# W_o of the first 1024 rows among the dense heads' groups, and position factors of two of five near groups on VectorE

**Profile.** One profiled execution on the slowest core, in us unless ns is written; L12 is line 12 of the kernel. 1 busy time (PEld: TensorE's weight loads), 2 busy tenths in 40 slices (PEclk: granted clock), 3 DMA queues, 4 the chain that ended last, 5 costly groups with the idle time before them and its releaser, 6 DMA issues.

```text
span 1424.3 us, 26200 instructions; the slowest of 8 cores (1413.5 to 1424.3 us)
## 1 busy us (share of the span) xinstructions
PE 1227.8 (86%) x8730; PEld 638.2 (45%) x8888; DVE 492.5 (35%) x916; ACT 737.2 (52%) x1341; POOL 244.8 (17%) x294
## 2 busy tenths in 40 slices
PE   2878888888987767999787787898999999999998
PEld 1344444444443444444454554454444444444443
DVE  6535445445543333442111111364312411411420
ACT  3545645655555977777799999533301301310310
POOL 4152151151160301254220000032000000000000
PEclk9998999999998999999999999999999999999999
DMA  9973973864669840343699314289611011002001
GB/s 196 175 116 87 153 102 96 156 94 109 75 82 158 255 94 24 106 137 105 133 147 178 86 44 132 88 231 232 101 60 60 0 45 74 1 30 89 1 30 59
DMA packets 106755, 147.54 MB, mean 104 GB/s; under 512 B 35389, under 2 KB 79421, under 8 KB 105856
## 3 DMA queue, kind: packets, MB, share of 16 engines
q1 hardware_dynamic: 77296, 104.90, 32.9%
q0 software_dynamic: 29328, 40.96, 16.3%
HBM read 126.00 MB, written 45.89 MB: 121 GB/s over the span
## 4 chain that ended last, share of the span: by engine, by line
PE 67%; ACT 14%; issue 7%; DVE 4%; SPq 3%; DMA 2%; POOL 1%; ACTq 0%; DVEq 0%; another core or an unknown queue 0%; POOLq 0%
PE pp L974 16%; PE pp L984 15%; ACT arena L1113 9%; PE pp L884 5%; PE pp L954 4%; PE pp L735 4%; PE pp L721 4%; PE pp L897 3%; PE pp L743 3%; PE pp L857 2%; PE pp L807 2%; PE pp L862 2%; PE pp L925 2%; PE pp L702 1%; PE pp L710 1%
## 5 line engine op out<-in xcount | busy, mean ns | idle before, releaser
L1113 ACT ACTIVATE arena<-pp,arena 128x1024 bf16<-128x1024 f32 (+7 forms) x384 | 294.3, 924 | 22.1 <-PE pp L884 14.6
L1139 ACT ACTIVATE arena<-pp 128x512 f32<-128x512 f32 x128 | 76.4, 597 | 316.1 <-PE pp L974 314.4
L974 PE MATMUL pp<-arena 128*128 128x512 bf16 x1003 | 223.1, 382 | 1.1
L984 PE MATMUL pp<-arena 128*128 128x512 bf16 x1004 | 220.6, 379 | 1.1
L884 PE MATMUL pp<-arena 128*128 128x512 bf16 (+3 forms) x587 | 170.9, 355 | 53.8 <-ACT arena L1113 37.9
L974 PEld LDWEIGHTS pp<-arena 128*128 128x128 bf16 x1024 | 100.8, 98 | 122.5 <-issue 3.3
L984 PEld LDWEIGHTS pp<-arena 128*128 128x128 bf16 x1024 | 100.2, 98 | 120.8
L925 PE MATMUL pp<-arena 128*128 128x65 bf16 x2176 | 132.7, 196 | 19.1 <-DVE arena L1370 6.3
L925 PEld LDWEIGHTS pp<-arena 128*128 128x128 bf16 x2176 | 114.6, 99 | 73.1 <-issue 23.4
L1411 DVE TENSOR_TENSOR arena<-arena 128x512 bf16<-128x512 f32 x128 | 88.7, 693 | 137.3 <-ACT arena L1139 137.3
L721 PE MATMUL pp<-arena 128*128 128x512 bf16 x368 | 92.5, 395 | 13.6 <-DVE arena L1243 6.3
(11 more groups left out here) (159 smaller groups left out, 1470.1 us busy)
## 6 DMA issues: line engine op xcount, KB each, us to landing
arena<-xr SPq DMA_DIRECT2D x48, 512.0 KB, 9.2
arena<-w_ff POOLq DMA_DIRECT2D x16, 1024.0 KB, 26.2
h_d<-arena SPq DMA_DIRECT2D x16, 512.0 KB, 8.9
arena<-h_d SPq DMA_DIRECT2D x16, 512.0 KB, 3.6
out<-arena SPq DMA_DIRECT2D x16, 512.0 KB, 2.6
vf_d<-arena SPq DMA_DIRECT2D x128, 32.5 KB
va_d<-arena SPq DMA_DIRECT2D x8, 520.0 KB
vb_d<-arena SPq DMA_DIRECT2D x8, 520.0 KB, 15.8
```

The costliest lines, as they stand in the source:

```text
L974: mm = e.matmul(ps[b], lhsT=W13[:, kk, f * 128:(f + 1) * 128], rhs=hnT4[:, c, kk, :], start=(kk == 0), stop=(kk == 7))
L984: mm = e.matmul(ps[b], lhsT=hid3[:, f, j * 128:(j + 1) * 128], rhs=w2_rows(f)[:, half * 512:(half + 1) * 512], start=(f == 0), stop=(f == 31))
L1113: e.activation(out=pf[:, i0 * 128:1024], in_=pairs[p][:, i0 * 128:1024], func=AF.Exp, scale=rkB3[:, n, h:h + 1]).then_inc(e_done, 1)
L1139: e.activation(out=rl[n % 2], in_=ps[b], func=AF.Relu).then_inc(free[b], 1)
```

**Timings so far.**

| what | value |
|---|---|
| time, median of 3 runs | 1427.16 us (1425.64 to 1431.77) |
| time of the profiled execution | 1425.9 us |
| its span, slowest core (core 4) | 1424.3 us |
| spans of the 8 cores | 1413.5 to 1424.3 us |
| TensorE / ScalarE / VectorE / GpSimd busy | 86% / 52% / 35% / 17% |

**Task.**

```python
xn = rms_norm(x, norm_mix_g)
proj = xn @ w_in                       # [qA|kA|vA|c_q|c_kv|k_rope]
# 8 heads A: three branches (window, dilation) (128,1), (512,4), (2048,16)
#   logits = q.k * scale + bias(distance), softmax; branches weighted by their sums
out_a = dilated_attention(qa, ka, va, rel_bias)
# 8 heads B: low-rank queries and keys, rotary part, dense causal softmax
out_b = causal_block_attention(qb, kb, vb)
h = x + concat([out_a, out_b]) @ w_o
hn = rms_norm(h, norm_ffn_g)
out = h + square(relu(hn @ w_ff1)) @ w_ff2   # w_ff1 1024x4096, w_ff2 4096x1024
```

**Modification.** The first 8 of the 16 row blocks go through W_o, sum, norm and transposes while the last dense heads run: one W_o matmul in each of 16 successive groups of every 26, from group 36 of that stretch on. They use pair 3 of the PSUM banks, and the dense groups of the second half use pairs 0 and 1 only. For these rows VectorE takes the sum of squares instead of ScalarE, and the finished attention output of those heads is turned back on pair 3. Of the later rows, 7 of 8 matmuls of the first two blocks are issued ahead of the last turn-back. In two of the five near groups of each tile (slots 7 and 8) the bias matmul is dropped: ScalarE takes the exponential of the bias table once for each pair of heads, and VectorE multiplies the exponentials by it. The input rows for W_o and both halves of w_o are loaded earlier, and the loads of w_ff2 are placed otherwise.

```diff
+EARLY = 8
+EARLY_AT, EARLY_STEP = 36, 26
 def order_attention(O, tiles, lag):
-    def turn_back(end):
+    def turn_back(end, M):
         t = O.nth("tq")
+        if M:
+            O.add("tq", t, 3, last_use.get(3))
+            last_use[3] = ("t", t + 1)
+            O.later(1 if end else 2, lambda: O.add("tc", t, 3))
+            return
...
+    def mixed_rows(i, at):
+        half, f = at // 8, at % 8
+        if f == 0:
+            b = 6 + half
+            u = O.use(b)
+            bank[i, half] = (b, u)
+            ready = last_use.get(3) if half == 0 or i == 0 else None
+            if half:
+                last_use[3] = ("w", bank[i, 0][1] + 1)
+            ready_of[i, half] = ready
+        b, u = bank[i, half]
+        O.add("wm", i, half, f, b, u, ready_of[i, half])
+        if f == 7:
+            O.add("we", i, half, b, u)
+            if half:
+                O.add("hy", i)
+                O.later(2, lambda: O.add("hl", i))
+                O.later(3, lambda: O.add("hr", i))
+    def rows_back(i):
+        u = O.use(6)
+        O.add("htr", i, 6, u, last_use.get(3))
+        last_use[3] = ("w", u + 1)
...
-        banks = SPB if kind == "b" else SPA
+        banks = SPB if kind == "b" and not M else SPA
...
+            if kind == "n" and unit[1] >= 7:
+                O.add("mn", k, load, unit, O.nth("mn"))
         if k >= lag:
             value(k - lag)
+        i, at = divmod(k - second - EARLY_AT, EARLY_STEP)
+        if k < len(groups) and 0 <= i < EARLY:
+            if at < 16:
+                mixed_rows(i, at)
+            elif at == 18 and (k - second - lag) // 64 > turned - 4:
+                turn_back(False, 1)
+                turned += 1
+            elif at == 24:
+                rows_back(i)
...
-bring(("b", 15, 1), ("lx",))
+bring(("b", 9, 1), ("lx",))
...
 def order_ffn(O):
-    for i in range(16 + 3):
+    begun = {}
+    for i in range(EARLY, EARLY + 2):
+        for half in range(2):
+            begun[i, half] = O.ring("wo", PB)
+            O.add("wo", i, half, *begun[i, half], 0, 7)
+    O.settle()
+    for i in range(EARLY, 16 + 3):
...
# TensorE, near group
-                        for hd in range(2):
+                        for hd in range(2 if slot < 7 else 0):
                             e.matmul(..., lhsT=ident, rhs=P["TT3"][...], start=True, stop=False)
...
-                                              start=False, stop=n == parts[-1][0])
+                                              start=slot >= 7 and n == parts[0][0], stop=n == parts[-1][0])
# ScalarE
+                if t[0] == "te":
+                    odd = PA[pair % 2]["TT3"][:, :, 896:1536]
+                    e.activation(out=odd, in_=odd, func=AF.Exp, scale=SCALE_A).then_inc(te_done, 1)
+            if t[0] == "hl":
+                q.wait_ge(h_ss, i + 1)
+                e.activation(out=ln, in_=ss, func=AF.Ln, scale=1.0 / 1024.0, bias=EPS).then_inc(h_ln, 1)
+            elif t[0] == "hr":
+                q.wait_ge(h_ln, i + 1)
+                e.activation(out=rs, in_=ln, func=AF.Exp, scale=-0.5).then_inc(h_rs, 1)
# VectorE
+                elif k == "mn":
+                    q.wait_ge(e_done, g + 1)
+                    q.wait_ge(te_done, load + 1)
+                    e.tensor_tensor(out=pv, in0=pv, in1=PA[load % 2]["TT3"][:, :, (slot + first_i) * 128:(slot + 4) * 128],
+                                    op=ALU.mult).then_inc(mn_done, 1)
+            if k == "hy":
+                e.tensor_tensor(out=hsq, in0=wt[i % 6], in1=wt[i % 6], op=ALU.mult).then_inc(h_sq, 1)
+                q.wait_ge(h_sq, i + 1)
+                e.tensor_reduce(out=small[:, 4 * (i % 2):4 * (i % 2) + 1], in_=hsq, axis=AXX, op=ALU.add).then_inc(h_ss, 1)
```

More of the change, by code:

```diff
@@ L326, in turn_back @@
         O.later(1 if end else 2, lambda: O.add("tc", t, p))
+    def mixed_rows(i, at):
[20 more added lines that the diff above has]
+        last_use[3] = ("w", u + 1)
+    bank, ready_of = {}, {}
     def score(k):
@@ L331, in score @@
             for what in before.get((kind, load, M), ()):
-                if what[0][0] == "l":
+                if what[0][0] == "l" or what[0] == "te":
                     O.later(6, lambda what=what: O.add(*what))
@@ L356, in value @@
             end = k == len(groups) - 1
-            if h % 2:
-                O.later(1 if end else 3, lambda: turn_back(end))
+            if h % 2 and not M:
+                O.later(3, lambda: turn_back(False, 0))
+            elif end:
+                O.later(2, lambda: turn_back(True, 1))
         elif last and kind == "f":
@@ L366, in value @@
             O.later(14, lambda: O.add("fm", d, M, h))
+    second = next(k for k in range(len(groups)) if groups[k][0] == "b" and groups[k][2])
+    turned = 4
     score(0)
@@ L412 @@
         bring(("n", _p, 1 + _k), ("tp", _p + 1, _k))
+for _p, _tile in enumerate([("b", 7, 0), ("f", 0, 1), ("n", 1, 0), ("n", 2, 0)]):
+    bring(_tile, ("te", _p))
 for _h in range(8):
@@ L419, in order_ffn @@
 def order_ffn(O):
-    for i in range(16 + 3):
+    begun = {}
[5 more added lines that the diff above has]
+    for i in range(EARLY, 16 + 3):
         if i < 16:
             for half in range(2):
-                b, u = O.ring("wo", PB)
-                O.add("wo", i, half, b, u)
+                if (i, half) in begun:
+                    O.add("wo", i, half, *begun[i, half], 7, 8)
+                else:
+                    O.add("wo", i, half, *O.ring("wo", PB), 0, 8)
             O.add("hx", i)
-        if i >= 3:
+        if i >= EARLY + 3:
             b, u = O.ring("T", TB)
-            O.add("htr", i - 3, b, u)
+            O.add("htr", i - 3, b, u, None)
         O.turn()
-        if i in (5, 9, 13):
-            O.add("w2", i // 4 - 1)
+        if i in (9, 11, 13):
+            O.add("w2", (i - 9) // 2)
     for g in range(3, 8):
@@ L515, in build_program @@
         rb_in, oh_in, eb_done = sem("rb_in"), sem("oh_in"), sem("eb_done")
-        ust_out, tt_dve, tt_act = [sem(f"ust_out{i}") for i in range(2)], sem("tt_dve"), sem("tt_act")
+        ust_out, h_sq, te_done = [sem(f"ust_out{i}") for i in range(2)], sem("h_sq"), sem("te_done")
         prep, trig_done, tab_done = sem("prep"), sem("trig_done"), sem("tab_done")
@@ L528, in build_program @@
         va_one, vb_one = sem("va_one"), sem("vb_one")
-        cq_sq, cqs_done, rq_ln, rq_done = sem("cq_sq"), sem("cqs_done"), sem("rq_ln"), sem("rq_done")
+        cq_sq, cqs_done, mn_done, rq_done = sem("cq_sq"), sem("cqs_done"), sem("mn_done"), sem("rq_done")
         q_sq, q_tmp, q_rope, q_red, q_ln, q_rs, q_n, qb_out = (sem(n) for n in (
@@ L644, in build_program @@
                     Q=KV[i]["Q"] if i < 2 else Qx[i - 2]) for i in range(4)]
+        osb = [A.f32(1024, parts=65) for _ in range(NOSB)]
         pb3 = [r3(A.b16(1024), 512) for _ in range(6)]
-        osb = [A.f32(1024, parts=65) for _ in range(NOSB)]
         obq3 = [r3(A.b16(1024), 128) for _ in range(2)]
@@ L678, in build_program @@
         wt = [late[:, i * 1024:(i + 1) * 1024] for i in range(6)]
+        xs_e = [W2b3[:, i, :] for i in range(2)]
+        hsq = W2b3[:, 2:4, :].rearrange("p a b -> p (a b)").bitcast(F32)
         A.top = base
@@ L826, in pair_ready @@
             if ready:
-                q.wait_ge({"e": e_done, "o": oc_done, "q": oq_done, "t": tq_done}[ready[0]], ready[1])
+                q.wait_ge({"e": e_done, "o": oc_done, "q": oq_done, "t": tq_done, "w": free[6]}[ready[0]], ready[1])
         def head_buf(load):
@@ L894, in pe_a @@
                         q.wait_ge(lv_in[load % 2], 32 * (load // 2 + 1))
+                        if unit[1] >= 7:
+                            q.wait_ge(mn_done, near_mask[g] + 1)
                         for n, i0, i1 in unit[2]:
@@ L936, in pe_a @@
                     mm.then_inc(tq_full, 1)
+                elif k == "wm":
+                    _, i, half, f, b, u, ready = t
+                    if f == 0:
+                        q.wait_ge(fm_done, 2 * (n_div - 2))
+                        q.wait_ge(tq_done, 4)
+                        q.wait_ge(wo_in, 32)
+                        q.wait_ge(free[b], u)
+                        pair_ready(q, ready)
+                    mixed = (mixA3 if f < 4 else mixB3)[:, f % 4, i * 128:(i + 1) * 128]
+                    mm = e.matmul(ps[b], lhsT=mixed, rhs=Wo3[:, f, half * 512:(half + 1) * 512],
+                                  start=(f == 0), stop=(f == 7))
+                    if f == 7:
+                        mm.then_inc(full[b], 1)
                 else:
@@ L941, in w2_rows, with xs_of @@
             return W2a3[:, f, :] if f < 8 else W2b3[:, f - 8, :] if f < 24 else W2c3[:, f - 24, :]
+        def xs_of(i):
+            return (xs_e if i < EARLY else xs_c)[i % 2]
         def pe_c(q, e, t):
@@ L945, in pe_c @@
             if k == "wo":
-                _, i, half, b, u = t
+                _, i, half, b, u, f0, f1 = t
                 q.wait_ge(e_done, n_groups)
                 q.wait_ge(fm_done, 2 * n_div)
```

(89 more changed lines are left out.)

**Effect.** The edit cost 1.5% of the run time.

| what | before | after |
|---|---|---|
| time, median | 1428.07 us (1425.64 to 1431.77, 4 runs) | 1450.03 us (lowest 1449.69, 4 runs) |
| ratio after / before | | 1.015, 95% interval 1.0119 to 1.0181 |
| spans of the 8 cores | 1413.5 to 1424.3 us | 1435.3 to 1448.5 us |
| mean granted TensorE clock of the cores | 0.971 to 0.980 | 0.957 to 0.965 |

The change makes the kernel 22 us slower. A program on all 8 cores has now and then a slower execution, in which the cores of one die show a lower granted clock (one of the four after, at 1545.67 us); the ratios compare the others. The granted clock is the share of TensorE's full clock, 2.4 GHz, that the profile shows as let through.

A forecast was written before the change was run, and what follows sets the result against it. ScalarE was taken to bound the second half of the dense heads, TensorE the work behind them and the near groups. 1427 - 33 (W_o, transposes) + 20 (given back) - 3 (near groups) = 1411 us, range 1400 to 1426.

The forecast's parts named there:

- Half of W_o and its transposes leave the path: Behind the dense heads, where TensorE alone sets the pace: 28.4 + 5.0 = 33 us of TensorE work go.
- Sixteen small Ln and Exp steps: Last dense heads, on ScalarE: 0.2 us each plus their hand-overs, 5 us added.
- VectorE's sums and two pairs of banks: Last dense heads: late scores matmuls no longer absorbed, and VectorE's sums between the masks, 9 us added.
- W_o's matmul makes a full group 1.09 us on TensorE: Last dense heads: against 1.01 us, about 80 of 128 such slots lose 0.08 us, 6 us added.
- the gaps in TensorE: Second half of the dense heads: about 35 us free in 180, to take the 33 us of TensorE work.
- The near groups gain 3 us: Near groups, held by TensorE: 64 bias matmuls go, ScalarE becomes the limit after about half, 3 us gained.
- The second feed-forward weights keep their slack: Weight loads of the feed-forward part: fetched earlier with the stage, slack before first use kept.
- The strongest way to the other side: Two pairs make each of 256 dense groups wait 0.16 us: 41 against 36 us, about 1432 us.
- the slower side: Whole kernel: slower by over 0.5%, chance 0.11.

**Why the prediction was wrong.**

The forecast was a gain of 16 us, 1411 us; the kernel lost 22 us, 1450.03 against 1428.07 us. Below, an early row is one of the 8 row blocks whose W_o, sum and norm run among the last dense heads, and "the stretch" is the time of those heads, the median of the 8 cores: 220.3 us before, 279.5 us after. The main cause is one placement: the Ln of each early row stands in ScalarE's queue only two groups behind VectorE's sum of squares, and ScalarE, which sets the pace there, stands still 3.9 us at each of the eight, 31.4 us in all. With Ln and Exp four groups later ("Ln late" below) and nothing else changed, the last dense heads took 247.2 us instead of 279.5 us and the kernel 1415.45 us instead of 1450.03 us, 8.1 us less than the kernel before beside it (1423.56 us). With Ln and Exp where the change has them, but VectorE's sums over 64 of the 1024 columns, the waits were 15.4 us and the stretch 260.0 us. The two runs cut the wait by different means, and the stretch follows it. The placement is not all of the miss: even with Ln late the gain was 8 us and not 16.

Point by point:

- *Half of W_o and its transposes leave the path: 33 us.* Right. The stretch behind the heads went from 69.5 to 38.9 us, 30.6 us, and TensorE's waits for the last rows' norm stayed (4.3 us before, 4.4 us after).
- *Sixteen small Ln and Exp steps cost 5 us on ScalarE.* This is the step that failed. It priced the instructions by how long they run (about 0.2 us each), and took their waits for short hand-overs. The chain of each row could have been estimated from the trace of the kernel before: W_o's residual sum on VectorE took 0.69 us a half there, and another VectorE step on 1024 columns 1.22 us; one sum, two such steps and the hand-overs are 3.5 to 4 us, while two groups of ScalarE are 2 us. Nor did the two groups give a lead: in the trace after, TensorE reached the last W_o matmul of a row at 733.77 us, and ScalarE ended the last exponential ahead of that row's Ln at 733.86 us, so it waited for the whole chain. Price found: 32 us, of which 28 are direct waits (31.4 to 3.7 us). Of the other 4 or 5, some 2 us are ScalarE's waits for TensorE on core 1 (22.0 to 19.7 us); the lower TensorE clock behind each stall is a likely part of it, but was not separated. Over the stretch the granted clock on core 1 was 0.91 after and 0.97 with Ln and Exp four groups later. The Trainium skill says in "TensorE: Matmul & The Clock Gate", section "Architectural detail", that the queues of ScalarE and VectorE are strictly first in, first out; the trace agrees, since ready scores stood 3.3 us behind the waiting Ln. The Trainium skill also says, in "TensorE: Matmul & The Clock Gate", section "What's actually happening", that an idle array drops to half rate, 1.2 GHz; the trace agrees, with a mean granted clock of 0.61 from 740 to 744 us, after TensorE had stood still for 4.28 us until 738.95 us.
- *VectorE's sums and two pairs of banks: 9 us together.* Right in kind, too small. Two pairs alone, put into the kernel before, cost 13.4 us (233.7 against 220.3 us). With Ln late, VectorE's sums still cost 8.7 us (247.2 us, against 238.5 us with sums of 64 columns): the Ln still waited 3.7 us for them, and causal masks stand behind them in VectorE's order, 5.2 us of TensorE's waits on one core. The traces show the cost of two pairs at the short groups at the end of each head: on one core, 11.0 us for the 112 groups narrower than 1024 columns and 2.7 us for the 144 full ones.
- *W_o's matmul makes a full group 1.09 us on TensorE against 1.01 us on ScalarE: 6 us.* Wrong. The value matmuls of 65 columns take 0.24 us a group, not the 0.43 us of the forecast, which had taken them for as costly as the scores. With Ln late, full groups that each carry a W_o matmul come every 1.00 us (timeline of core 1; line 1205 is the exponential, 947 the scores, 990 the values, 1011 W_o):

```profile
719.73 16.80 ACT L1205 ACTIVATE arena<-pp,arena 128x1024 bf16<-128x1024 f32 x18
719.99 0.59 PE L947 MATMUL pp<-arena 128*128 128x512 bf16 x2
720.42 0.41 PE L990 MATMUL pp<-arena 128*128 128x65 bf16 x8
720.66 0.38 PE L1011 MATMUL pp<-arena 128*128 128x512 bf16 x1
720.99 0.59 PE L947 MATMUL pp<-arena 128*128 128x512 bf16 x2
```

  Scores start at 719.99, values at 720.42, W_o at 720.66 and the next scores at 720.99 us, with about 0.1 us to spare behind W_o's 0.22 us. Making the early W_o matmuls 64 columns wide gained only 1.5 us of the stretch, with Ln late. So the gaps in TensorE were real and W_o does fit them.
- *The near groups gain 3 us.* Right, a little small: 5.7 us in the two traces, and 5.5 us in that stretch where this part was put alone into the kernel before (ratio 0.996, interval 0.9926 to 0.9993).
- *The second feed-forward weights keep their slack.* No sign against it: the feed-forward part takes 447.5 us on core 0 before and 447.4 us after.
- *The strongest way to the other side: each of 256 groups waits 0.16 us because of two pairs, 41 us, 1432 us.* Right in direction, since the kernel did get slower, and wrong in cause: two pairs give 13.4 us. Its sum is also short: 1427 - 36 + 41 = 1432 us leaves out the 11 us that the forecast itself put on W_o's matmuls and on Ln and Exp; with them it is 1443 us. The chance of 0.11 for the slower side was too low for a forecast in which all waits between engines were one guess of 9 us.

The 59.2 us by which the last dense heads grew, by the medians of the runs: two pairs 13.4; Ln too early 32.3; VectorE's sums 8.7; and 4.8 for what is left (238.5 against 233.7 us), of which the Ln and Exp steps themselves run 3.1 us and W_o's load is about 1.5 us. The parts were taken off one after another, so each holds for that order. With the 5.7 and 30.6 us saved elsewhere and 0.8 us at the start, the sum is 59.2 - 5.7 - 30.6 + 0.8 = 23.7 us, against 22 us measured. The kernel with Ln late is in turn 8.1 us faster than the kernel before, and the parts say about the same: 26.9 us lost in the stretch (247.2 - 220.3), 5.2 us saved from the first dense to the last near exponential and 30.6 us behind the heads. Not tried: W_o of the early rows on other banks, so that the heads keep three pairs, and the sum of squares on another engine.

**What to carry to other kernels.**

Work that is put into the gaps of one engine can be limited by the small steps that it leaves on the engine without gaps. For each such step, add up the chain that it waits for (here 0.69 + 1.23 + 1.22 us and hand-overs) and put it later in the queue by more than that, counted from when the chain really starts; its own 0.2 us say nothing of its price. In a profile, look at the idle time before the cheap groups of the engine that sets the pace, not at the costliest groups. And price a buffer that is taken from a pipeline at its short groups too: here they bore 11.0 of 13.7 us on one core.

**What the runs showed of the hardware.**

- A stall on one engine can lower another's clock. Behind ScalarE's stall of 3.9 us TensorE was idle for 4.28 us, until 738.95 us, and its mean granted clock from 740 to 744 us was 0.61. Taking away 27.7 us of ScalarE's waits for the sum, by moving the Ln, shortened the stretch by 32.3 us.
- Eight matmuls of 65 columns with their weight loads pass in 0.24 us, start to start, at a granted clock of 1.00, although the profile lists a mean of 194 to 202 ns for one: the records overlap, and the start-to-start distance is what adds up.
- On VectorE, the product of exponentials and factors (128x1024 in bf16, 4 of the 32 with 768 columns) has a median of 0.68 us (547 to 1639 ns), from the list of its line on core 1 after.
